# The first four modulation units fetched in two halves each, and a fourth warming matmul on zeros

**Trace summary.** The page is one execution under the profiler, slowest core; times in us unless marked ns, Lnnn a source line. Parts: engine busy times, 40 slices in busy tenths (PEclk is TensorE's granted clock), DMA queues, the critical chain, the costliest instruction groups (busy, mean ns, idle before and its releaser), DMA issues.

```text
span 519.8 us, 10281 instructions; the slowest of 8 cores (511.3 to 519.8 us)
## 1 busy us (share of the span) xinstructions
PE 500.5 (96%) x3780; PEld 470.1 (90%) x3780; DVE 259.0 (50%) x617; ACT 111.0 (21%) x260; POOL 25.8 (5%) x49
## 2 busy tenths in 40 slices
PE   8889799999999999999999999999999999999994
PEld 7679698565779999999999999999999999999994
DVE  2497688788864354545344316657422233341113
ACT  3444346434543210001010000000120000101000
POOL 0200100011110000000000000000000000000000
PEclk9989898999999888888889888888888888898998
DMA  7999999999999999999999999999999999910001
GB/s 223 329 338 340 336 341 330 332 337 339 341 333 337 340 329 342 337 336 342 324 330 336 347 335 339 341 338 327 342 338 331 342 335 330 333 63 1 2 1 40
DMA packets 22449, 152.81 MB, mean 294 GB/s; under 512 B 2416, under 2 KB 3840, under 8 KB 4352
## 3 DMA queue, kind: packets, MB, share of 16 engines
q1 hardware_dynamic: 16640, 110.21, 64.1%
q0 software_dynamic: 5760, 41.95, 22.6%
HBM read 151.62 MB, written 0.52 MB: 293 GB/s over the span
## 4 chain that ended last, share of the span: by engine, by line
PE 88%; DMA 5%; DVE 3%; issue 2%; ACT 1%; DVEq 0%; SPq 0%; ACTq 0%
PE ps L779 67%; DMA xt<-x_all 5%; PE ps L687 4%; PE ps L716 3%; PE ps L518 2%; PE ps L694 2%; PE ps L709 2%; PE ps L443 1%; PE ps L557 1%; PE ps L502 1%; PE ps L801 1%; DVE spare L1152 1%; PE ps L529 1%; PE ps L563 1%; PE ps L620 0%
## 5 line engine op out<-in xcount | busy, mean ns | idle before, releaser
L779 PE MATMUL ps<-h,wx 128*128 128x131 f32 (+2 forms) x1312 | 171.5, 301 | 0.0
L779 PEld LDWEIGHTS ps<-h,wx 128*128 128x128 f32 x1312 | 170.8, 216 | 0.0
L1092 DVE SCALAR_TENSOR_TENSOR ada_ring<-ada_ring,cs_l 128x1024 f32<-128x1024 f32 x80 | 94.6, 1220 | 0.5 <-DVE kvt L1248 0.2
L779 PE MATMUL ps<-h,wk 128*128 128x131 f32 (+2 forms) x480 | 63.9, 305 | 0.0
L779 PE MATMUL ps<-hid,wx 128*128 128x128 f32 (+1 forms) x512 | 63.6, 292 | 0.0
L779 PEld LDWEIGHTS ps<-h,wk 128*128 128x128 f32 x480 | 63.6, 220 | 0.0
L779 PEld LDWEIGHTS ps<-hid,wx 128*128 128x128 f32 x512 | 63.3, 208 | 0.0
L1047 ACT ACTIVATE gate_s<-gate_r 128x130 f32<-128x130 f32 (+1 forms) x44 | 17.7, 403 | 151.1 <-DVE gate_r L1348 150.9
L1330 DVE SCALAR_TENSOR_TENSOR x<-ps,mods,x 128x130 f32<-128x130 f32 (+1 forms) x32 | 11.2, 351 | 69.8 <-PE ps L779 69.2
L1353 DVE TENSOR_TENSOR up_r<-ps,rstd 128x131 f32<-128x131 f32 (+1 forms) x44 | 12.9, 294 | 61.2 <-PE ps L779 61.2
L1439 POOL DMA_DIRECT2D ada_ring<-ada x40 | 21.3, 533 | 391.0 <-DVE ada_ring L1092 246.3
(11 more groups left out here) (176 smaller groups left out, 423.5 us busy)
## 6 DMA issues: line engine op xcount, KB each, us to landing
wx<-stream SPq DMA_DIRECT2D x61, 1024.0 KB, 28.3
ada_ring<-ada POOLq DMA_DIRECT2D x40, 1024.0 KB, 11.7
wk<-stream SPq DMA_DIRECT2D x25, 1024.0 KB, 24.9
ada_ring<-ada SPq DMA_DIRECT2D x8, 1024.0 KB, 16.5
xt<-x_all SPq DMA_DIRECT2D x5, 1024.0 KB, 24.8
uq_w<-attn_w SPq DMA_DIRECT2D x1, 2048.0 KB, 34.6
dq_w<-attn_w SPq DMA_DIRECT2D x1, 1024.0 KB, 30.3
dkv<-w_dkv SPq DMA_DIRECT2D x1, 768.0 KB, 17.3
```

What stands on the lines that cost most here:

```text
L779: last = mm(ps[:, g % BANKS, 0:cols], weight(), a, start=k == 0, stop=k == len(parts) - 1)
L1092: STT(out=row, in0=row, scalar=1.0, in1=cs[0][:], op0=ALU.mult, op1=ALU.mult, accum_out=mods[:, col:col + 1]).then_inc(ada_d, 1)
```

**Old kernel.**

- time, median of 2 runs: 521.74 us (520.42 to 523.06)
- the profiled execution's own time: 521.39 us
- its span, slowest core (core 5): 519.8 us; all cores 511.3 to 519.8
- TensorE matmul busy: 500.5 us, 96%
- VectorE busy: 259.0 us, 50%
- DMA: 152.81 MB, mean 294 GB/s
- share of PE in the chain that ended last: 88%; DMA 5%; DVE 3%

**Computes.**

```python
silu_c = jax.nn.silu(c)
for i in range(DEPTH):                                    # 2 layers
    sh1, sc1, g1, sh2, sc2, g2 = jnp.split((silu_c @ ada_w[i] + ada_b[i])[:, None, :], 6, axis=-1)
    h = modulate(rmsnorm(x, norm_mix[i]), sh1, sc1)       # h * (1 + scale) + shift
    if mixer == MIXER_MLA:                                # layer 0; silu(c_ctx) for the context
        h_c = modulate(rmsnorm(ctx, norm_mix[i]), mc[0], mc[1])
        y, y_c = mla_mixer(h, h_c, ...)
    else:                                                 # layer 1
        y = short_conv(h, ...)
    x = x + g1 * y
    x = x + g2 * swiglu(modulate(rmsnorm(x, norm_ffn[i]), sh2, sc2), ...)
return rmsnorm(x, final_norm)
```

**Change tried.** The first four modulation units come in two transfers each: the columns 0 to 511 of both row halves, counted on `in_ada`, and the columns 512 to 1023, counted on a new semaphore `in_half`. The transposes of banks 0 and 1 wait for the first, those of banks 2 and 3 for the second. One transfer before had 128 pieces of 8 KB, contiguous on both sides; a half has 256 pieces of 2 KB. The zero matmuls ahead of the first transpose are four where they were three.

```diff
+    in_half = [sem(f"in_half{n}") for n in range(ADA_SLOTS)]
...
         def ada_in(u):
             if u >= ADA_SLOTS:
                 sp.wait_ge(turn_mm, 4 * (u - ADA_SLOTS + 1))
+            else:
+                for part in range(2):
+                    cols = slice(4 * P * part, 4 * P * (part + 1))
+                    sp.dma_start(ada_ring[:, u, :, cols],
+                                 ada[u + EARLY].rearrange("p (a n) -> p a n", a=2)[:, :, cols])                        .then_inc((in_ada, in_half)[part][u], 16)
+                return
...
         def turned_unit(u):
-            pe.wait_ge(in_ada[u], 16)
             for b in range(4):
+                if b == 0:
+                    pe.wait_ge(in_ada[u], 16)
+                elif b == 2:
+                    pe.wait_ge(in_half[u], 16)
...
         pe.wait_ge(zero_set, 1)
-        for _ in range(3):
+        for _ in range(4):
             mm(ps[:, 0, 0:2 * P], ...)
```

**Forecast.** The prediction took the first 20 us as bound by TensorE's chain beside a nearly full DMA queue; terms of +1 to -2 us, mostly hidden behind the queue, came to about zero: 521.5 us expected, range 516.5 to 525.5 us.

**After the run.** Change in run time: +0.58%.

| | before | after |
|---|---|---|
| median | 521.72 us (13 runs, 520.14 to 524.48) | 524.65 us (15 runs, 523.59 to 528.17) |
| ratio, 95% interval | | 1.0058 (1.0029 to 1.0088): slower, but far less than 2% |
| profiled execution; its span | 521.39 us; 519.8 us | 523.61 us; 522.0 us |
| squares of the third token chunk start, mean of 8 cores | 42.97 us | 46.08 us |
| weight stream starts, mean of 8 cores | 163.4 us | 165.6 us |

The changed kernel is slower by 0.58%, about 3.0 us. The last two rows, read from one profile of each kernel, show that about 3 us are lost by 46 us and 2.2 us of them are still there where the long weight stream begins. The squares are ScalarE's first work on a token chunk (for the norm); they wait for the chunk's landing, or for TensorE if that is later.

What follows compares the result with a forecast made beforehand.

Steps and rivals of the forecast that it cites:

- the sum: TensorE's chain in the first 20 us: between +1 and -2 us, mostly hidden behind the DMA queue, about zero in the end.
- the strongest way to a slower kernel: DMA queue: the 4.2 MB move slower in 2 KB than 8 KB pieces; 268 GB/s for 326 gives about 524.5 us.
- bytes set the landing: Token chunk issued at 18.61 us, 24.76 us in flight: megabytes already queued ahead set when it lands.
- the landing does not hang on the moment of the chunk's issue: Token chunk behind the full DMA queue: bytes set when it lands, not its issue at 18.61 us.
- The zero matmul: TensorE, in front of the condition's transpose: one more zero matmul adds 0.97 us, a third of 2.90 us.
- hoped-for gain: First 16 spreading matmuls on TensorE: longer warm-up may return 1.96 us, and 0.99 us of the first 16 transposes.
- The halves remove no wait.: TensorE's first transposes: they follow the condition's spreading directly, so the halves remove no wait that the chain shows.

**Why the prediction missed.**

**The main cause.** The first four modulation units, 4.2 MB, moved more slowly in halves than whole, in a stage whose pace is the DMA queue's. With the halves alone, and three zero matmuls, the kernel took 1.0051 times the time of before (1.0034 to 1.0069); with the fourth zero matmul alone 1.0009 (0.9992 to 1.0026). A half takes 2 KB and leaves 2 KB along each row in HBM. With the halves alone one core of each pair of neighbours (cores 0 and 1, 2 and 3, and so on) fell behind: 209 to 215 GB/s beside 274 to 285 between 2 and 20 us, where whole units gave 270 to 290 on all cores. In the changed kernel three pairs were uneven (224 to 229 beside 270 to 283), and in the fourth both cores moved less. When the same 2 KB pieces were read from a source stored in the order of the halves, all cores moved 267 to 272 GB/s and the ratio fell to 1.0027 (1.0010 to 1.0044); the squares of the third token chunk (ScalarE's first work on it), which had been 4.2 us late, were 1.2 us late. So the skipping is half of the loss or more (the intervals of the two ratios overlap); the rest comes with shorter pieces or twice as many transfers, and the runs do not say which.

The Trainium skill, "HBM Reference", section Specifications (TRN2), says that the two cores of a domain share its bandwidth. That alone does not explain the trace: the core that kept its rate moved no more than with whole units (283 GB/s for 278 beside a neighbour at 224 for 283), and which cores share a domain no run here shows. Why one of two falls behind stays open. The Trainium skill, "DMA: Bandwidth & Descriptors", section Specifications, gives 512 B as the smallest transfer for line rate. By that the size of 2 KB pieces should cost nothing. The runs do not decide it: in twice as many transfers of 2 KB pieces a pair of cores moved 493 GB/s with the skip and 537 without, for 561 with whole units of 8 KB pieces, and of the last difference no run shows how much is the size.

**The step that failed.** The prediction set the sum to about zero because it held the queue's rate over these 4.2 MB, and so the landing of the third token chunk, for unchanged. That term was left at nothing without a reason: nothing in the trace of before showed a transfer in 2 KB pieces, and on a path that the prediction itself had found to be set by bytes a loss of rate counts in full. Between 2 and 20 us a pair of cores moved 505 GB/s for 561 in the mean, the third chunk's squares began 3.1 us later in the mean of the cores, and the time rose by 2.9 us between the medians. The prediction did name the slower rate of short pieces, as the strongest way to a slower kernel, and its price there, 524.5 us, is close to the measured 524.65. That is luck in part: its 268 GB/s was the rate of whole units from 5 to 9 us, the profiled core moved 163 and 150 GB/s from 5 to 12 us and then 359, and half of the loss or more is the skipping and not the size of the pieces. The forecast was no change (521.5 us); the time lies near the upper end of the range of 516.5 to 525.5 us.

**What held, and how far.** That bytes set the landing held on the cores that fell behind. The three worst cores of the changed kernel moved 45 to 61 GB/s less for 18 us, 0.8 to 1.1 MB, which at the queue's 340 GB/s is 2.4 to 3.2 us by estimate; their third chunks' squares began 2.7, 3.3 and, on the profiled core, where TensorE's clock fell too, 4.5 us later. It does not account for all cores: core 0 had moved as much by 20 us as before (281 GB/s for 280) and then 307 for 340 from 20 to 30 us, about 1 us by estimate, but its third chunk was 2.5 us late.

The prediction also said that the landing does not hang on the moment of the chunk's issue. That held only in part. The chunk is issued behind a reload that waits for the transposes of the third unit, so a late unit delays it: the issue moved by 0.5 us in the mean of the cores with the change (18.98 to 19.50 us), and by 2.0 of 4.2 us with the halves alone. With the source stored in the order of the halves it was not later than with whole units (18.72 us for 18.94).

Little of the delay was taken back in the changed kernel: behind 60 us the chain of the slowest core is TensorE's almost without a gap. It is not so on every core. With the halves alone, where TensorE's granted clock was 0.985, the four cores that had fallen behind ended at 484.2 to 484.9 us, and cores 0, 3 and 6 at 481.6 to 482.3, no later than with whole units (481.0 to 483.4), though their third chunks were late too.

**The zero matmul.** It was priced at 0.97 us in front of the condition's transpose, and took 0.85. No cost of it shows, as forecast: with it alone the third chunk's squares began at 42.95 us for 42.97. Its hoped-for gain, fast matmuls in the spreading of the condition (2.0 us for 3.75), came on two of eight cores in the changed kernel and on one of eight before; with the matmul alone it came on four, and each of these then waited 0.69 to 1.33 us for the first unit to land. Over all profiles it is 11 of 24 cores with four zero matmuls and 15 of 56 with three, where one kernel had four of eight as well. So it is not shown that the fourth matmul brings the gain.

**"The halves remove no wait."** This was read from the chain of the slowest core. On five of the other seven cores of the kernel before, the first transposes did wait for the first unit, by 0.22 to 2.48 us. The halves could help there, and on two cores of the changed kernel the transposes began at 7.7 and 7.8 us, where before they began at 8.8 to 9.7. It bought nothing that lasted: the squares of the third chunk began on both at 46.0 to 46.1 us, for 43.4 and 42.7 before.

**A second path: TensorE's clock.** On the profiled core the waits for late halves came before a fall of TensorE's granted clock to 0.52 between 24 and 28 us, after 1.65 us of work in 4 us, and 16 of its matmuls took 1.91 us where they had taken 1.00. That core's third chunk was the latest, 47.99 us. With the halves alone core 5 again had a clock of 0.50, from 24 to 36 us, and the longest span, 485.3 us, though its queue had not fallen behind (281 GB/s). So this path can set the slowest core, but it adds little to the loss: core 7 of the changed kernel kept a clock of 1.00 from 20 to 28 us, its third chunk was late too (46.0 us for 42.7), and its span was as long as core 5's (522.0 us); with the halves alone three of the cores that had fallen behind kept 1.00 in that stretch and ended at 484.2 to 484.7 us.

**What to carry to other kernels.**

Before a transfer is cut to let its first part be used sooner, ask whether anything behind it in the same queue is waiting for bytes; if so, the cut has to keep the rate, and one that leaves gaps in the source row can lose it, as here. If a cut is wanted, store the source in the order of the cuts. Ask too what is issued behind a wait for the slowed transfer. Look at all cores: a mean, or the slowest core alone, hides that one of two neighbours falls behind.

**What the runs showed of the hardware.**

- Transfers that take every other 2 KB (or one half of 4 KB) of a row made most pairs of neighbours unequal, 209 beside 284 GB/s in one, with nearly the same busy share of the DMA engines (0.87 and 0.94): on the core that falls behind the same busy time moves fewer bytes. Which neighbour it is, and whether early or late in the first 20 us, differed from run to run.
- Transfers to 64 neighbouring partitions moved 207 to 222 GB/s on every core from 12 to 20 us, at a share of 1.01 to 1.05. In the same stretch whole units, to 128 partitions, moved 313 to 334 in the kernel of before, and transfers to every second partition, also 64, moved 309 to 323.
